# Attention heads 3 to 7: each map's scores contract 64 array rows instead of 128, position as a bias in the exponential

## The edit

For heads 3 to 7 (`h >= PACK`) the score matmul of map 0 reads partitions 0 to 63 alone, that of map 1 partitions 64 to 127 alone. The position comes in as a bias of the exponential, one number for each key (partition): slope times key position less a reference position of the query block, made by GpSimd in a small tile for each block; what depends on the query alone falls out of the softmax. The mask of an odd diagonal tile is now a product like that of an even one, with a second mask tile of a constant. Both maps' scores are issued ahead of the mask products, for all heads. Heads 0 to 2 keep the augmented rows.

```diff
-    mkd = nc.dram_tensor("mk", [128, 128], F32, kind="ExternalInput").ap()
+    mkd = nc.dram_tensor("mk", [128, 256], F32, kind="ExternalInput").ap()
...
-    maskb = TA.take([128, 128], BF16)
+    maskb = TA.take([128, 2, 128], BF16)
+    kb = [TA.take([128, NT], F32) for _ in range(4)]
...
+    t_kb = sig('t_kb')
+    PACK = 3
...
+        def key_bias(h, m):
+            if h < 8:
+                if h > PACK:
+                    e.wait_ge(t_e.h, 80 * (h - 1) + MEND[m])
+                t_kb.on(e.tensor_scalar(out=kb[m], in0=pp[:, PP_KPOS:PP_KPOS + NT], scalar1=pp[:, PP_Q512 + m:PP_Q512 + m + 1],
+                                        scalar2=2.0 ** -(h + 1), op0=ALU.subtract, op1=ALU.mult))
+
         for h in range(7):
...
                 e.wait_ge(t_s.h, 80 * h + MEND[m])
-                load_qaug(h + 1, m)
+                if h + 1 < PACK:
+                    load_qaug(h + 1, m)
+                else:
+                    key_bias(h + 1, m)
...
-                e.wait_ge(qaug_ld[m].h, 32 * (h + 1))
+                if h < PACK:
+                    e.wait_ge(qaug_ld[m].h, 32 * (h + 1))
...
             for a in range(2):
                 KTx, QTx = (KTb, QTb) if a else (KTa, QTa)
                 bk = bank(2 * (T % 2) + a)
-                ins = e.matmul(bk[:, c0:512], lhsT=KTx[:, i * 128:(i + 1) * 128], rhs=QTx[:, m * 512 + c0:(m + 1) * 512],
+                r = slice(64 * a, 64 * a + 64) if h >= PACK else slice(0, 128)
+                ins = e.matmul(bk[:, c0:512], lhsT=KTx[r, i * 128:(i + 1) * 128], rhs=QTx[r, m * 512 + c0:(m + 1) * 512],
                                start=True, stop=True)
-                if i >= 8 * m and i % 2 == 0:
-                    ins = e.matmul(bk[:, c0:c0 + 128], lhsT=identb, rhs=maskb, start=False, stop=True, skip_group_check=True)
+            for a in range(2):
+                if i >= 8 * m and (i % 2 == 0 or h >= PACK):
+                    ins = e.matmul(bank(2 * (T % 2) + a)[:, c0:c0 + 128], lhsT=identb, rhs=maskb[:, i % 2, :], start=False, stop=True,
+                                   skip_group_check=True)
             t_s.on(ins)
...
-            t_e.on(e.activation(out=Pb[T % 3][:, :, c0:512], in_=psum[:, 2 * (T % 2):2 * (T % 2) + 2, c0:512],
-                                func=AF.Exp, scale=0.125))
+            if h >= PACK:
+                if i == 0:
+                    e.wait_ge(t_kb.h, 4 * (h - PACK) + m + 1)
+                t_e.on(e.activation(out=Pb[T % 3][:, :, c0:512], in_=psum[:, 2 * (T % 2):2 * (T % 2) + 2, c0:512],
+                                    func=AF.Exp, scale=0.125, bias=kb[m][:, i:i + 1]))
+            else:
+                t_e.on(e.activation(out=Pb[T % 3][:, :, c0:512], in_=psum[:, 2 * (T % 2):2 * (T % 2) + 2, c0:512],
+                                    func=AF.Exp, scale=0.125))
...
-def _make_mask():
+def _make_mask(c):
+    mk = np.zeros((128, 2, 128), np.float32)
     kk = np.arange(128)[:, None]
     qq = np.arange(128)[None, :]
-    return np.where(kk <= qq, 0.0, NEG).astype(np.float32)
+    mk[:, 0] = np.where(kk <= qq, 0.0, NEG)
+    mk[:, 1] = 0.0 if c == 1 else NEG
+    return mk.reshape(128, 256).copy()
```

More of the change, by code:

```diff
@@ L859, in attn_pool @@
         load_wd(0)
-        mask_ld.on(e.dma_start(out=maskb, in_=mkd), 16)
+        mask_ld.on(e.dma_start(out=maskb.rearrange("p a b -> p (a b)"), in_=mkd), 16)
         e.wait_ge(t_set.h, 4)
@@ L1507, in _prep_inputs @@
         m['pp'] = _make_pp(c, f(conv_w)[0], f(conv_b)[0], f(b_merge)[0])
-        m['mk'] = _make_mask()
+        m['mk'] = _make_mask(c)
         m['kaug'], m['qaug'], m['qmsk'] = _make_aug(c)
```

## The computation

```python
dist = qpos[:, None] - key_pos[None, :]
causal = dist >= 0
bias = -slopes[:, None, None] * dist.astype(f32)      # slope of head h is 2 ** -(h + 1)
s = jnp.einsum('bhmqd,bhmkd->bhmqk', qb, k) + bias[None, :, None]
s = jnp.where(causal, s, -jnp.inf)
p = jax.nn.softmax(s, axis=-1)
a = p[:, :, 0] - lam_full * p[:, :, 1]
return jnp.einsum('bhqk,bhkd->bhqd', a, vf)
```

## The kernel as it stood

| | us |
|---|---|
| median of 3 runs | 2205.92 (2203.43 to 2426.19) |
| the profiled execution | 2205.92 |
| its span (slowest core; all cores 2185.1 to 2204.6) | 2204.6 |
| TensorE busy | 1918.9 (87%) |
| ScalarE busy | 1025.1 (46%) |
| VectorE busy | 937.3 (43%) |
| GpSimd busy | 493.7 (22%) |

### Its profile

How to read it: one execution, slowest core, us unless ns; L and a number is a source line. 1 busy time by engine, 2 the same in 40 slices (tenths; PEclk the granted TensorE clock), 3 DMA queues, 4 the chain that set the end, 5 groups by cost and what they waited for, 6 DMA issues and landing times.

```text
span 2204.6 us, 45479 instructions; the slowest of 8 cores (2185.1 to 2204.6 us)
## 1 busy us (share of the span) xinstructions
PE 1918.9 (87%) x15401; PEld 1206.8 (55%) x15586; DVE 937.3 (43%) x1849; ACT 1025.1 (46%) x1705; POOL 493.7 (22%) x768
## 2 busy tenths in 40 slices
PE   2689889868999898989999996999957699999996
PEld 2567667655666666766666764444423244444442
DVE  4668778755453535353535442122225021121225
ACT  4646556544767666766666665211114211111133
POOL 4534445341010101010000001233200323323230
PEclk9999999989999999999999998999979799999999
DMA  9600211012010101010101002444243622222002
GB/s 245 152 2 2 30 13 20 2 22 29 2 17 2 17 2 17 2 17 2 16 5 14 2 2 17 42 39 39 20 115 95 115 39 39 39 39 39 1 35 118
DMA packets 98908, 80.51 MB, mean 37 GB/s; under 512 B 71512, under 2 KB 80472, under 8 KB 98648
## 3 DMA queue, kind: packets, MB, share of 16 engines
q0 software_dynamic: 87920, 40.69, 15.4%
q1 hardware_dynamic: 10768, 36.91, 5.1%
HBM read 109.88 MB, written 8.39 MB: 54 GB/s over the span
## 4 chain that ended last, share of the span: by engine, by line
PE 73%; DVE 10%; issue 6%; DMA 4%; ACT 3%; POOL 2%; DVEq 1%; SPq 0%; ACTq 0%; POOLq 0%
PE psum L1348 10%; PE psum L1337 10%; PE psum L1154 10%; PE psum L941 9%; PE psum L920 9%; PE psum L901 5%; PE psum L898 5%; PE psum L491 3%; PE psum L478 3%; PE psum L903 3%; DVE big L687 2%; PE psum L514 2%; PE psum L1226 2%; ACT big L986 1%; DMA big<-xl 1%
## 5 line engine op out<-in xcount | busy, mean ns | idle before, releaser
L986 ACT ACTIVATE big<-psum 128x1024 bf16<-128x1024 f32 (+3 forms) x640 | 558.2, 895 | 277.9 <-PE psum L920 161.1
L941 PE MATMUL psum<-big 128*128 128x129 bf16 x4352 | 349.2, 220 | 0.3 <-ACT big L986 0.3
L941 PEld LDWEIGHTS psum<-big 128*128 128x128 bf16 x4352 | 290.7, 98 | 103.4 <-issue 1.1
L920 PE MATMUL psum<-big 128*128 128x512 bf16 (+3 forms) x1160 | 319.8, 343 | 29.1 <-ACT big L986 23.1
L1337 PE MATMUL psum<-big 128*128 128x512 bf16 x1003 | 222.0, 381 | 20.8 <-DMA big<-w 19.7
L1348 PE MATMUL psum<-big 128*128 128x512 bf16 x1004 | 222.3, 379 | 18.4 <-DVE big L1377 8.7
L1377 DVE TENSOR_TENSOR big<-psum,big 128x512 f32<-128x512 f32 x128 | 87.0, 689 | 354.6 <-PE psum L1348 354.6
L1154 PE MATMUL psum<-big 128*128 128x512 bf16 x1008 | 225.1, 383 | 12.4 <-DMA big<-w_in 11.3
L1359 ACT ACTIVATE big<-psum 128x512 f32<-128x512 f32 x128 | 76.5, 597 | 338.2 <-PE psum L1337 334.2
L1337 PEld LDWEIGHTS psum<-big 128*128 128x128 bf16 x1024 | 100.5, 98 | 141.6 <-issue 21.9
L1348 PEld LDWEIGHTS psum<-big 128*128 128x128 bf16 x1024 | 99.1, 98 | 141.7 <-issue 24.3
(11 more groups left out here) (159 smaller groups left out, 2404.8 us busy)
## 6 DMA issues: line engine op xcount, KB each, us to landing
big<-xl SPq DMA_DIRECT2D x48, 512.0 KB, 8.1
big<-w POOLq DMA_DIRECT2D x8, 2048.0 KB, 13.6
big<-w_in POOLq DMA_DIRECT2D x48, 256.0 KB, 5.8
out<-big SPq DMA_DIRECT2D x16, 512.0 KB, 2.6
big<-w_in POOLq DMA_DIRECT2D x8, 512.0 KB, 12.1
big<-vb SPq DMA_DIRECT2D x5, 512.0 KB, 6.5
big<-w_a POOLq DMA_DIRECT2D x8, 256.0 KB, 6.4
big<-w_m POOLq DMA_DIRECT2D x8, 256.0 KB, 6.7
```

The costliest lines, as they stand in the source:

```text
L920: ins = e.matmul(bk[:, c0:512], lhsT=KTx[:, i * 128:(i + 1) * 128], rhs=QTx[:, m * 512 + c0:(m + 1) * 512], start=True, stop=True)
L941: ins = e.matmul(oreg(a, u), lhsT=Pb[T % 3][:, a, u * 128:(u + 1) * 128], rhs=Vg[:, i, 0:129], start=(i == 0 and (u == 0 or (u == 3 and a ...
L986: t_e.on(e.activation(out=Pb[T % 3][:, :, c0:512], in_=psum[:, 2 * (T % 2):2 * (T % 2) + 2, c0:512], func=AF.Exp, scale=0.125))
```

## Measured

About level: a run takes 0.39% more time than it did.

| | before | after |
|---|---|---|
| median, us (7 runs each) | 2205.92 | 2213.32 |
| ratio, 95% interval | | 1.0039 (1.0028 to 1.0051) |
| span of the slowest core, us | 2204.6 | 2210.8 |
| TensorE busy, us | 1918.9 | 1947.7 |
| ScalarE busy, us | 1025.1 | 1057.4 |

The account below looks back on a forecast made before the run. TensorE was taken to set the pace in attention. From 2206 us, 64 net saved stream came off, 10 for ScalarE and score banks and 32 for changes of array form came back: 2184 us, range 2140 to 2260.

Parts of the forecast that it names:

- what the rest of the pipeline leaves of the saving: Attention steps: ScalarE's exponential and two-deep score banks keep four steps near 4.5 us, against 4.35 of TensorE work; costs some 10 us.
- 72.5 us of stream saved: Score matmuls, heads 3 to 7: two 64-row matmuls stream side by side, halving about 29 us a head, 14.5 us saved.
- about 2150 us for free changes of form: Whole kernel: the time expected if TensorE's changes between full array and halves cost nothing, near 2150 us.
- The price of a change of form: TensorE, every step: 800 changes between full array and halves, each exposing an estimated 0.04 us beyond waits, 32 us.
- The rival named in the prediction: TensorE: array runs empty at every change, whole 0.17 us tail shows 800 times, 135 us; about 2275 us; slower by over 2%: 0.25.
- The bias: Exponential in heads 3 to 7: the bias was said to lie off the path, with no cost counted.
- The odd masks: Diagonal tiles: 32 added mask products of 128 columns per head, 0.05 us each, cost 1.7 us a head.

## Afterwards

### Why the prediction was wrong

The time, 2213 us, lay inside the range of 2140 to 2260, but the forecast was 22 us faster, and the kernel became 7 us slower.

**The main cause: switching the array between full and halves gives back nearly all that the halves save.** The change makes the two score matmuls of a step contract 64 rows each, side by side, and a full-width pair then streams 0.21 us less. But going from the full array to halves leaves 0.08 to 0.11 us empty, and going back 0.11 to 0.12: a step without projection takes 0.89 us of TensorE, and took 0.88 with full rows. With all 128 rows restored in heads 3 to 7, bias and masks kept, the kernel took 2217.8 us against 2213.3 for the changed kernel, with ratios to the kernel before of 1.0052 and 1.0039. A run that streams as few score columns as the changed kernel, but with no change of form (map 1's scores left out, map 0's with full rows), took 2181.2 us. So 36.6 us could be gained by the shorter stream, and the 800 changes of form take back 32 of them. The bias operand of the exponential and the mask products of the odd diagonal tiles, about 9 us together, turn the small rest into a loss. That it is the change of form that costs is shown by two further changes in each of 210 steps: the kernel then took 2253.2 us, by the ratios 36 more than with halves uncut. With the same cut of the matmuls, full rows and no change of form it took 2231.7, 12 more than with full rows uncut.

**The step of the prediction that failed: what the rest of the pipeline leaves of the saving.** The prediction took only 10 us off (72.5 us of stream saved, 8.5 lost to the odd masks, 64 net) for steps in which ScalarE and the two pairs of score banks would set the pace, and so had 54 us left before it priced the changes. In the run with half the score columns and no change of form, some 72 us of stream were gone against the run with full rows, and 36.6 us of time: 36 us were lost where 10 were put. The term was worked out as 4.5 us for four full steps against 4.35 of TensorE work; in that run four such steps took 4.86 us, with a stream of 4.42 (read in head 4). In a step without projection TensorE then needs 0.67 us and the exponential over 1.0, and the two pairs of score banks do not carry enough work over from the steps with projections. In a stretch of 470 us TensorE waited 30.4 us for the exponential, against 6.9 with full rows, and 21.7 us for VectorE, against 12.0. The prediction had about 2150 us for free changes of form; that run, with none, took 2181.2, 24 us less than the kernel before on the same chip (2205.4). It keeps the bias, so the longer exponential may be part of the 36 us; how much of them is not shown. With the changes of form in place the limit hardly shows: there TensorE waited 5.5 us for the exponential in the same stretch.

**The price of a change of form came out near, in part by luck.** The prediction put it at 32 us for 800 changes, 0.04 us each beyond what hides behind waits, with no row to support it. The stream loses about 0.10 us at each, some 80 us in 800; the time shows 32 (2213.3 less 2181.2). Further changes in the steps that were cut cost 0.06 us each. The rival named in the prediction, that the array runs empty at each change and the whole tail of 0.17 us shows, 135 us in all, had the right kind of loss and too high a price. The Trainium skill (TensorEngine Tiling (Array Packing), Key Properties) says that changing the tiling mode drains the TensorE. The trace agrees in that 0.08 to 0.12 us stay empty at a seam; that the array empties whole is not shown, as the next matmul starts 0.06 us ahead of the drawn end of the pair.

**The bias was not free.** The prediction left it off the path. With the bias tile an exponential takes 1112 ns in place of 1023. Most steps hide it behind TensorE; without the operand the changed kernel took 2208.4 us, a ratio of 1.0021 against 1.0039: about 4 us.

**The odd masks** (mask products for the odd diagonal tiles) were put at 1.7 us a head, 8.5 in all. Without them the ratio was 1.0017 against 1.0039: about 5 us. The term was right in kind and somewhat large.

The ratios have intervals 0.2 to 0.4% wide and bear only the order of size of such differences. The traces are sharper. From the transpose that closes block 0 of head 3 to the last one of the attention, on one core:

| kernel | us |
|---|---|
| before | 502.5 |
| after (the changed kernel) | 509.4 |
| after, scores with all 128 rows | 512.8 |
| after, exponential without its bias | 505.9 |
| after, no odd masks | 504.3 |
| after, map 0's scores with full rows, map 1's left out | 477.2 |

So the halves net of their gaps are worth -3.4 us, the bias costs 3.5 and the odd masks 5.1: 5.2 together, of 6.9 measured. The rest of 1.7 us is open. No run took back the order of the mask products, or the bias tile that GpSimd makes in place of the transfers of position rows. The order cost nothing in heads 0 to 2 (245.0 us for the same blocks before, 244.9 after); in heads 3 to 7 neither was tried alone.

### What to carry to other kernels

Packing two half-contraction matmuls side by side saved 0.21 us a pair here, and the two changes of form around each pair cost 0.21. Count the seams first: by these numbers two pairs between a pair of changes would save twice what the changes cost. That is an estimate, and no run here grouped them. Before shortening TensorE's part of a pipeline, compare each kind of step with the engine that is next in line, and not the averages over the stage: TensorE busy for 92% and ScalarE for 67% looked like room for 14 us a head, and half of it was there. An operand that moves work off TensorE can lengthen the instruction that takes it.

### What the hardware showed that was not expected

- The gap at a change between full array and two halves hardly depends on what lies around it: 0.11 us from products of 129 columns to a pair of halves, 0.08 from projections of 512 columns, 0.11 to 0.12 on the way back.
- Next to a change of form the weight loads do not run ahead. With full rows those of the products start 0.22 us ahead of the first product (1210.07 and 1210.29), while the scores stream; after a pair of halves they start 0.01 us ahead (1197.59 and 1197.60). Whether the gap is the wait for the stream's tail or for this first load is not shown.
- Two matmuls of 64 rows and 512 columns on different halves took 0.39 us together, as against 0.38 for one with full rows.
- An exponential with a per-partition bias tile took 89 ns more at 1024 columns (1023 to 1112) and the same 89 ns more at 256 (384 to 473).
